# Turning the normalised numerators by a transposing transfer instead of on TensorE, in a hybrid mLSTM/pooling trunk

**Profile.** The page is one execution under the profiler, slowest core; times in us unless marked ns, Lnnn a source line. Parts: engine busy times, 40 slices in busy tenths (PEclk is TensorE's granted clock), DMA queues, the critical chain, the costliest instruction groups (busy, mean ns, idle before and its releaser), DMA issues.

```text
span 732.1 us, 15925 instructions; the slowest of 8 cores (727.3 to 732.1 us)
## 1 busy us (share of the span) xinstructions
PE 685.0 (94%) x4545; PEld 397.7 (54%) x4545; DVE 403.7 (55%) x942; ACT 349.6 (48%) x752; POOL 118.6 (16%) x320
## 2 busy tenths in 40 slices
PE   1899999999999999899998999998998799999995
PEld 1655545545445566666666666666674345455542
DVE  2874727347273366555566654665335546666653
ACT  2753433323233566565666665665654534333421
POOL 2450000000000112111111211311112102111120
PEclk9999999999999999999999999999999999999999
DMA  8999121110232533262192632643525756555422
GB/s 204 311 199 154 30 45 30 14 32 15 60 73 53 113 95 88 67 166 85 51 194 91 144 95 67 139 123 87 134 70 123 181 177 202 187 185 179 167 94 110
DMA packets 50963, 84.83 MB, mean 116 GB/s; under 512 B 4126, under 2 KB 39074, under 8 KB 50866
## 3 DMA queue, kind: packets, MB, share of 16 engines
q1 hardware_dynamic: 45410, 64.41, 27.9%
q0 software_dynamic: 5472, 19.42, 16.4%
HBM read 75.83 MB, written 27.85 MB: 142 GB/s over the span
## 4 chain that ended last, share of the span: by engine, by line
PE 86%; issue 4%; DVE 3%; DMA 3%; ACT 2%; POOL 0%; SPq 0%; DVEq 0%; ACTq 0%; POOLq 0%
PE ps L683 46%; PE ps L1273 16%; PE ps L984 5%; PE ps L965 2%; DMA yT<-xp 2%; PE ps L1115 2%; PE ps L703 2%; PE ps L1107 2%; PE ps L1154 2%; PE ps L1158 2%; PE ps L1222 1%; PE ps L1105 1%; DMA xnT<-xp 1%; PE ps L1016 1%; PE ps L988 1%
## 5 line engine op out<-in xcount | busy, mean ns | idle before, releaser
L683 PE MATMUL ps<-xnT,wslot 128*128 128x512 bf16 (+2 forms) x1920 | 385.6, 350 | 8.1 <-ACT reg_t L831 3.7
L683 PEld LDWEIGHTS ps<-xnT,wslot 128*128 128x128 bf16 x1920 | 170.5, 99 | 165.2 <-issue 10.8
L1273 PE MATMUL ps<-wslot,yT 128*128 128x512 bf16 x556 | 124.2, 382 | 1.0 <-DVE xnT L1303 1.0
L1198 POOL TENSOR_TENSOR stt<-stt,mhalf 128x1 f32<-128x1 f32 x68 | 37.4, 549 | 354.1 <-DVE stt L1191 354.1
L1180 DVE BATCH_NORM_STATS2 stt<-ps 128x6 f32<-128x256 f32 x68 | 29.2, 429 | 107.6 <-PE ps L1107 107.6
L1273 PEld LDWEIGHTS ps<-wslot,yT 128*128 128x128 bf16 x556 | 53.6, 98 | 64.0 <-issue 3.1
L898 DVE SCALAR_TENSOR_TENSOR yT<-ps,cst,yT 128x512 bf16<-128x512 f32 (+1 forms) x40 | 26.5, 670 | 61.7 <-ACT yT L808 59.9
L1006 ACT ACTIVATE reg_a<-ps,EX 128x256 bf16<-128x256 bf16 (+1 forms) x68 | 32.5, 478 | 57.6 <-PE ps L988 57.6
L984 PE MATMUL ps<-wslot,xnT 128*128 128x256 bf16 (+1 forms) x432 | 56.0, 273 | 0.7
L1303 DVE TENSOR_TENSOR xnT<-ps,xnT 128x512 f32<-128x512 f32 x34 | 23.3, 688 | 49.5 <-PE ps L1273 46.6
L984 PEld LDWEIGHTS ps<-wslot,xnT 128*128 128x128 bf16 (+1 forms) x432 | 41.4, 97 | 16.0 <-issue 1.7
(11 more groups left out here) (177 smaller groups left out, 847.7 us busy)
## 6 DMA issues: line engine op xcount, KB each, us to landing
reg_a<-sC SPq DMA_DIRECT2D x64, 256.0 KB, 3.4
C_sample<-reg_a SPq DMA_DIRECT2D x64, 256.0 KB, 2.4
wslot<-wi POOLq DMA_DIRECT2D x28, 512.0 KB, 7.4
yT<-xp SPq DMA_DIRECT2D x16, 512.0 KB, 7.8
xnT<-xp SPq DMA_DIRECT2D x16, 512.0 KB, 4.7
y_prompt<-xnT SPq DMA_DIRECT2D x16, 512.0 KB, 2.9
wslot<-wo POOLq DMA_DIRECT2D x8, 512.0 KB, 7.7
C_prompt<-reg_a SPq DMA_DIRECT2D x4, 256.0 KB, 3.4
```

The costliest lines, as they stand in the source:

```text
L683: ins = pe.matmul(out=ps[:, bank, 0:n], lhsT=wt[:, k, f0:f0 + 128], rhs=xnT[:, k, c0:c0 + n], start=(k == 0), stop=(k == 7))
L1198: pool.tensor_tensor(out=s[:, 11:12], in0=s[:, 10:11], in1=mhalf[:, :], op=ALU.pow).then_inc(*tick("pool_pow", i))
L1273: ins = pe.matmul(out=ps[:, bank, :], lhsT=yT[:, ic, c0:c0 + 128], rhs=wt[:, o0:o0 + 512], start=(ic == 0), stop=(ic == 15))
```

**Timings so far.**

| | us |
|---|---|
| median of 3 runs (lowest to highest) | 732.91 (732.64 to 733.06) |
| profiled execution: its own time | 733.62 |
| profiled execution: span of the slowest core (others from 727.3) | 732.1 |
| TensorE busy (matmul) | 685.0 (94%) |
| TensorE weight loads (overlap) | 397.7 (54%) |
| VectorE busy | 403.7 (55%) |
| ScalarE busy | 349.6 (48%) |
| GpSimd busy | 118.6 (16%) |
| TensorE in the chain that ended last | 86% |
| SyncE's and ScalarE's transfers, share of 16 DMA engines | 27.9% |

**Task.**

```python
num = inter[..., None] * einsum('bhtd,bhde->bhte', q, C) + einsum('bhts,bhse->bhte', s, v)
h = num / maximum(abs(qn), exp(-m_t))[..., None]
...
hn = (ht - mu) * rsqrt(var + EPS) * mhln_w          # per head, over 256 features
y_b = hn * sigmoid(o) * silu(z_b)
y = concatenate([y_a, y_b], axis=-1).astype(h.dtype) @ w_out
```

**Patch.** The two TensorE transposes of each of the 68 chunks (16 prompt chunks and one of samples, per head) go away, and so does their use of PSUM bank 2. In their place SyncE issues one transposing transfer from SBUF to SBUF, of 128x256 bf16 (64 KB), into one of three new tiles `hT`. Its place in SyncE's order is between the load and the store of the samples' memory of the step. VectorE's multiplication with the gates reads `hT` instead of PSUM and is placed at the head of the next step (s+3), ahead of the masking of the scores; before, it stood in step s+2 between the two state updates. In the last head the output product waits for that multiplication, one step later than before. The region that holds the tiles is moved and made 6 words longer, so that `hT` is aligned.

```diff
--- before.py
+++ after.py
@@ -244,12 +244,6 @@
                 seq.append((("U", h1, t1), 4))
                 if t1 >= 1:
                     seq.append((("US", h1, t1 - 1), 7))
-        if s >= 2:
-            h2, t2 = step_of(s - 2)
-            if t2 >= 1 and h2 < 4:
-                seq.append((("ph", h2, t2), 2))
-            if t2 == 16:
-                seq.append((("ph", h2, SC), 2))
         if fill_last(s):
             rotate(after, range(2))
     seq.append((("pout",), 7))
@@ -329,6 +323,7 @@
         wslot = [sb(f"wslot{i}", [128, 8, 256], BF16) for i in range(8)]
         qT = sb("qT", [128, 2, TY], BF16)
         kT = sb("kT", [128, 2, TT], BF16)
+        reg_a = sb("reg_a", [128, 6656])
         cst = sb("cst", [128, C_N])
         ones = sb("ones", [128, 128])
         ident = sb("ident", [128, 128], BF16)
@@ -379,7 +374,6 @@
                     a = a.rearrange("p (a b) -> p a b", b=shape[2])
                 return a
 
-        reg_a = sb("reg_a", [128, 6650])
         reg_b = sb("reg_b", [128, 1024])
         reg_g = sb("reg_g", [128, 640])
         reg_t = sb("reg_t", [128, 2330])
@@ -409,7 +403,7 @@
         g_rs = cv.get([4, 16])
         g_rt = cv.get([16, 4])
 
-        cv = Carve(reg_a, 6650)
+        cv = Carve(reg_a, 6656)
         u_ = [cv.get([128, UW]) for _ in range(2)]
         sp_tok = [cv.get([120, 2, 256]) for _ in range(2)]
         pp_stage = cv.get([16, 2, 256])
@@ -435,6 +429,8 @@
         sTm = [cv.get([128, 128], BF16) for _ in range(3)]
         hn = [cv.get([128, 256], BF16) for _ in range(3)]
         ktok = cv.get([128, 256], BF16)
+        cv.off = -(-cv.off // 8) * 8
+        hT = [cv.get([128, 2, 128], BF16) for _ in range(3)]
         cv = Carve(reg_b, 1024)
         Csb = [cv.get([128, 2, 256], BF16) for _ in range(2)]
         zband = cv.get([128, 4, 248], BF16)
@@ -941,9 +937,6 @@
 
         def h_of(ct):
             return hn[2 if ct == SC else ct % 2]
-
-        def ph_of():
-            return psb(2)[:, 256:512].rearrange("p (d t) -> p d t", t=128)
 
         def num_use(h, ct):
 
@@ -1206,30 +1199,41 @@
             act.wait_ge(*due("pool_h", i))
             if ct == SC:
                 if h >= 1:
-                    act.wait_ge(*due("pe_H5", h - 1, SC))
+                    act.wait_ge(*h_turned(h - 1, SC))
             elif ct >= 3:
-                act.wait_ge(*due("pe_H5", h, ct - 2))
+                act.wait_ge(*h_turned(h, ct - 2))
             elif h >= 1:
-                act.wait_ge(*due("pe_H5", h - 1, 14 + ct))
+                act.wait_ge(*h_turned(h - 1, 14 + ct))
             use = num_use(h, ct)
             act.activation(out=h_of(ct)[:, :], in_=ps[:, bank_of[use], 0:256], func=AF.Identity, scale=s[:, 11:12],
                            bias=s[:, 12:13]).then_inc(*freed(use))
 
-        def pe_H5(pe, h, ct):
-            pe_claim(pe, ("ph", h, ct))
-            pe.wait_ge(*is_free(num_use(h, ct)))
-            for dc in range(2):
-                ins = pe.transpose(out=ph_of()[:, dc, :], in_=h_of(ct)[:, dc * 128:(dc + 1) * 128], identity=ident[:, :])
-            ins.then_inc(*tick("pe_H5", h, ct))
+        def h_slot(ct):
+            return 2 if ct == SC else ct % 2
+
+        def h_turned(h, ct):
+
+            return due(f"hT{h_slot(ct)}", h, ct)
+
+        def sp_H5(sp, h, ct):
+            sp.wait_ge(*is_free(num_use(h, ct)))
+            if ct == SC:
+                if h >= 1:
+                    sp.wait_ge(*due("dve_H5", h - 1, SC))
+            elif ct >= 3:
+                sp.wait_ge(*due("dve_H5", h, ct - 2))
+            elif h >= 1:
+                sp.wait_ge(*due("dve_H5", h - 1, 14 + ct))
+            sp.dma_start_transpose(out=hT[h_slot(ct)], in_=h_of(ct)).then_inc(*land(f"hT{h_slot(ct)}", h, ct))
 
         def dve_H5(dve, h, ct):
             c0 = out_c0(ct)
-            dve.wait_ge(*due("pe_H5", h, ct))
+            dve.wait_ge(*h_turned(h, ct))
             for dc in range(2):
                 yv = yT[:, 8 + 2 * h + dc, c0:c0 + 128]
-                ins = dve.scalar_tensor_tensor(out=yv, in0=ph_of()[:, dc, :], scalar=mh2[:, 2 * h + dc:2 * h + dc + 1], in1=yv,
+                ins = dve.scalar_tensor_tensor(out=yv, in0=hT[h_slot(ct)][:, dc, :], scalar=mh2[:, 2 * h + dc:2 * h + dc + 1], in1=yv,
                                                op0=ALU.mult, op1=ALU.mult)
-            ins.then_inc(*freed(("ph", h, ct)))
+            ins.then_inc(*tick("dve_H5", h, ct))
 
 
         def pe_nout(pe):
@@ -1267,7 +1271,7 @@
                 if j == 0 and half == 0 and ic % 2 == 0:
                     pe.wait_ge(*due(f"w{WO_SLOT[ic // 2]}", "wo", ic // 2))
                 if half == 0 and ic == 14:
-                    pe.wait_ge(*is_free(("ph", 3, j + 1)))
+                    pe.wait_ge(*due("dve_H5", 3, j + 1))
                 wt = wslot[WO_SLOT[ic // 2]][:].rearrange("p k c -> p (k c)")
                 o0 = 1024 * (ic % 2) + 512 * half
                 ins = pe.matmul(out=ps[:, bank, :], lhsT=yT[:, ic, c0:c0 + 128], rhs=wt[:, o0:o0 + 512], start=(ic == 0), stop=(ic == 15))
@@ -1281,7 +1285,7 @@
                 if ic % 2 == 0:
                     pe.wait_ge(*due(f"w{WO_SLOT[ic // 2]}", "wo", ic // 2))
                 if ic == 14:
-                    pe.wait_ge(*is_free(("ph", 3, 1)))
+                    pe.wait_ge(*due("dve_H5", 3, 1))
                 wt = wslot[WO_SLOT[ic // 2]][:].rearrange("p k c -> p (k c)")
                 o0 = 1024 * (ic % 2)
                 ins = pe.matmul(out=ps[:, bank, :], lhsT=yT[:, ic, 0:128], rhs=wt[:, o0:o0 + 512], start=False, stop=(ic == 15))
@@ -1409,14 +1413,7 @@
                             pe_NS(pe, h1)
                         if t1 >= 1:
                             pe_T1(pe, h1, t1 - 1)
-                if s >= 2:
-                    h2, t2 = step_of(s - 2)
-                    if t2 >= 1 and h2 < 4:
-                        pe_H5(pe, h2, t2)
-                    if t2 == 16:
-                        pe_unit(pe, after[-1])
-                        pe_H5(pe, h2, SC)
-                if s == 1:
+                if t == 1 and h < 4:
                     pe_unit(pe, after[-1])
                 if fill_last(s):
                     for u in after:
@@ -1503,6 +1500,12 @@
             dve.wait_ge(*due("act_gate", "EX"))
             for s in range(NSTEP):
                 h, t = step_of(s)
+                if s >= 3:
+                    h3, t3 = step_of(s - 3)
+                    if t3 >= 1:
+                        dve_H5(dve, h3, t3)
+                    if t3 == 16:
+                        dve_H5(dve, h3, SC)
                 for use in sum(fill_of(s - 1), []) if s >= 1 else []:
                     if use[0] == "z":
                         dve_gate_y(dve, use[1], use[2])
@@ -1530,12 +1533,6 @@
                         else:
                             dve_stats(dve, h1, t1)
                         dve_U(dve, h1, t1)
-                if s >= 2:
-                    h2, t2 = step_of(s - 2)
-                    if t2 >= 1 and h2 < 4:
-                        dve_H5(dve, h2, t2)
-                    if t2 == 16:
-                        dve_H5(dve, h2, SC)
                 if s >= 1:
                     h1, t1 = step_of(s - 1)
                     if h1 < 4 and t1 >= 1:
@@ -1545,6 +1542,8 @@
                             dve_stats(dve, h1, SC)
                 if s >= 57:
                     dve_out_norm(dve, s - 57)
+            dve_H5(dve, 3, 16)
+            dve_H5(dve, 3, SC)
             dve_out_add(dve, 14, 1)
             dve_out_norm(dve, 13)
             for j in (15, 16):
@@ -1683,6 +1682,14 @@
                         J = 16 * h1 + t1 - 1
                         if J + 4 < 64:
                             load_C(J + 4)
+                if s >= 2:
+                    h2, t2 = step_of(s - 2)
+                    if t2 >= 1:
+                        sp_H5(sp, h2, t2)
+                    if t2 == 16:
+                        sp_H5(sp, h2, SC)
+                if s >= 1:
+                    if h1 < 4 and t1 >= 1:
                         sp.wait_ge(*is_free(("US", h1, t1 - 1)))
                         sp.dma_start(out=C_sample[t1 - 1, h1].rearrange("(dc p) e -> p dc e", p=128), in_=Cf[J % NCF][:]
                                      ).then_inc(*land(f"cf{J % NCF}", "store", J))
```

**Estimate beforehand.** TensorE was taken to set the pace in the heads' steps. Removing two transposes from 68 chunks saves 7.5 us, the transfer just fits its budget, so 733 - 7 = 726 us, range 720 to 768.

**After the run.** Run time went up by 2.7%.

The change made the kernel slower: 752.82 us (751.94 to 754.48, 4 runs) against 732.98 us (732.64 to 733.44, 4 runs), a ratio of 1.0268 with a 95% interval of 1.0245 to 1.029. The spans of the profiled cores lie between 740.5 and 751.9 us. Now and then the cores of one die show a lower granted clock and the run takes longer, whichever kernel it is; such slow runs are left out of every comparison.

What follows compares the result with a forecast made beforehand.

Steps and rivals of the forecast that it cites:

- the price of a pair: TensorE in the steps of the heads: two transposes cost about 0.11 us of its line per chunk, not 0.28 us.
- the total: TensorE's line over all 68 chunks: removing the transposes saves 68 x 0.11 = 7.5 us, most of which stays.
- a budget of 5.7 us: Transposing transfer, issue to landing: about 5.7 us available, as VectorE's multiplication may start as late as 427.65.
- about 5 us: Transposing transfer in SyncE's queue: load's time as bound plus wait behind the 256 KB load, some 5 us; just fits.
- The other side: Transfer takes about 7 us, holding up VectorE's masking; each of 68 steps grows 0.65 us, giving 770 us; slower: chance 0.4.

**Why the prediction was wrong.**

**The main cause of the outcome.** The transfer that turns the numerators shares the DMA engines with the weight loads that GpSimd issues during the steps. With two or three of these in flight it lands only when they are done: 11.3, 15.0, 12.2 and 14.1 us after its issue, while with none in flight the median is 3.3 us (2.3 to 6.7). As VectorE's multiplication stood at the head of its step, ahead of the masking of the scores and the gate products, VectorE, ScalarE and TensorE stood still one after the other. On the slowest core these four stretches cost 3.9 + 9.7 + 4.7 + 9.2 = 27.5 us. The proof is the pair of runs with the weight loads cut to a sixteenth: there the changed kernel took 0.9901 of the time of before (0.9878 to 0.9924) where the unchanged one took 0.9993, while with whole loads it took 1.0268. The loads in flight so cost 3.7%, about 27 us, and turned a gain of some 7 us into a loss of 20.

**The gain: the price of a pair was right, the total came near by luck.** The forecast said that two transposes cost TensorE 0.11 us a chunk, 7.5 us in all, and not the 0.28 us that their records last. In the first three heads an undisturbed step became just 0.11 us shorter, 5.54 instead of 5.65 us. In the last head it became 0.38 us shorter: there the weight load of the transposes began only after a gap of 0.35 us, so that from the last state update to the output product 0.60 us went by (596.84 to 597.44, core 2) and after the change 0.22 us (629.14 to 629.36). With the weight loads cut, the changed kernel was 0.92% faster than its control, about 6.7 us. That looks like the forecast gain, but it is a sum of other terms. On the core where both traces were compared, the steps gave some 9.6 us and a unit of output product that the kernel before ran twice and the changed one runs once gave 3.5 us; the start of the output product, where TensorE now waits for the multiplication of the same step, took 6.4 us back. The forecast had neither of the last two.

**The step that failed: a median as the price of a wait that occurs in every step.** The forecast set a budget of 5.7 us from issue to landing, which was about right (the four long landings less what their stretches cost leave 5.0 to 7.5 us), and filled it with about 5 us, taken from the load ahead in the queue, "that itself takes 3.4 us". 3.4 us is the median of 64 loads, and no bound. The trace of before had the spread (the load by its source line, slowest core):

```profile
DMA to landing us min/median/max: 2.6/3.4/15.7
```

and the stretch with three weight loads had the reason (the transfers of 360 to 377 us, before: KB each, median us to landing):

```profile
wslot<-wi POOLq DMA_DIRECT2D x3, 512.0 KB, 11.0
C_sample<-reg_a SPq DMA_DIRECT2D x3, 256.0 KB, 11.2
reg_a<-sC SPq DMA_DIRECT2D x2, 256.0 KB, 10.9
```

Those transfers could be 11 us late without harm: the load is issued four chunks ahead, and nobody waits for the store soon. The new transfer went into the same traffic with 5.7 us to spare. Read by stretch, they give its price. The load of the samples' memory took 10.7, 15.7, 8.9, 11.1, 11.3 and 11.3 us in the six stretches with two or three weight loads of the trace before; the transfer took 11.3, 15.0, 12.2, 14.1, 10.5 and 8.4 us in the same six after. Four of them were over the budget and on the path; the last two, in longer steps of the last head, cost nothing.

**The other side was seen, with the wrong shape.** It was forecast as about 7 us for every transfer, half of the excess lost in each of 68 steps, 770 us. That 752.8 us lies between the two forecasts says nothing for either. What came was few and long: the median landing was 4.2 us, within the budget, and the loss sat in four stretches (27.5 us) and at the start of the output product (6.5 us), where other transfers of the same queue and the later step made the wait. It was not the transposing form either: a plain copy of the same 64 KB in the same place cost nearly as much, 750.6 us against 752.8, with landings up to 14.4 us. Nor was it mainly the place behind the load of the samples' memory: with the transfer ahead of that load the kernel still took 746.9 us, and the four landings 9.8 to 12.6 us; in the worst of them the last transfer ahead in the queue had landed 9.9 us earlier.

**Lateness alone was not what cost; its place in VectorE's order made it dear.** With the same transfers, but the multiplication moved behind the masking and the state updates of the same step for three of the four heads, the kernel took 736.7 us, 1.0049 of before (1.0031 to 1.0067): 16 of the 20 us came back. That still isn't faster than before; in the worst stretch a landing of 14.3 us was too long for that order too, and VectorE waited 4.82 us and ScalarE 3.88 us. The half clock behind such a wait adds to it: the eight matmuls after the 7.91 us wait of the worst stretch took 1.86 us at a granted clock of 0.50 (1.2 GHz) instead of 1.04 us.

What stays open: how the DMA engines share their time between the two queues. In each of the four stretches the transfer landed within about a microsecond after the last weight load; in the worst one so did the plain copy, and the transfer issued ahead of the load. The Trainium skill (DMA: Bandwidth & Descriptors, section Queues, rings and completion order) says that an engine alternates between queues packet by packet. The trace agrees so far that both queues move in the stretch (from 366.5 to 382 us 1.07 MB of SyncE's and 1.57 MB of GpSimd's), in 1327 and 432 packets. The plain copy made 144 packets a transfer instead of 288, and larger ones, which changed the landing little; no run changed the packets of the weight loads, so why the transfer ends only with them is not shown.

**What to carry to other kernels.**

Before work moves from an engine into a transfer with a deadline in every step, read the landings of the transfers in that stretch by stretch, maximum beside median: a transfer that has slack today hides how late the queue can be. Count bulk loads of other queues as part of the price, and put the consumer of the transfer at the end of its engine's step, so that a late one stops only what needs it. An engine that works in order passes each wait on to all that stands behind it, and the price of one 15 us landing can exceed the gain of sixty good ones.

**What the runs showed of the hardware.**

A transposing transfer of 128x256 bf16 from SBUF to SBUF landed 2.3 us after its issue at the best (a plain copy: 1.8 us) and held SyncE's queue for 1.17 us at the least (0.47 us). It made 288 packets, all under 512 bytes as far as the counts of the page tell (23,710 - 4,126 = 19,584 more of them for 68 transfers); the plain copy made 144, 16 of them under 512 bytes. Half the packets did not make the long landings much shorter (14.4 against 15.0 us at the most, each on the slowest core).

A transfer of 64 KB issued behind two or three loads of 512 KB from another engine's queue landed within a microsecond after the last of them: in all six such stretches of the changed kernel, and in the worst stretch also as a plain copy and with only a store ahead of it that had long landed.
